# One decode-layer kernel: two input-projection stages merged into one that prepares each block of x once

### What is the reference?

```python
mod = silu(c) @ ada_w + ada_b
shift, scale, gate = split(mod, 3)
h = rmsnorm(x, norm_w) * (1 + scale) + shift        # x: 2048 x 1024
z = h @ w_in                                        # w_in: 1024 x 1952
q_lat = rmsnorm(z[:, 0:256], q_norm_w)              # latent columns, 0:416
ckv   = rmsnorm(z[:, 256:384], kv_norm_w)
kr    = rope(z[:, 384:416], pos)
g_att = z[:, 416:928]                               # gate columns
u     = z[:, 928:1440]                              # pool columns
g_pool= z[:, 1440:1952]
# pool branch: four groups of 128 columns, windows 2, 4, 8, 16 over the rows
pooled = window_sum(u) / count - u
y = (pooled @ w_pool + b_pool) * pool_scale * silu(g_pool)
```

### Which lines change?

The latent and mix stages become one. All 1952 columns of w_in are held as high and low parts. Their raw values are loaded in ten pieces, at the end of the modulation stage, into the place of the low part, and each piece is split in the first step of the merged stage: high parts on ScalarE, low parts by turns on VectorE and GpSimd. A block of x is loaded and prepared once. x, h32, `ps_z`, `ps_a`, `ps_y`, the latent rows and the gate rows have one buffer each, the pooled and mixed values share one, and the high and low parts of h have three slots of 128 rows for two blocks of a pair. The odd block of a pair is prepared first. The rms of x and of the latents is made on GpSimd by a power of -0.5 in place of a square root on ScalarE and a reciprocal on VectorE. The samples come at the end: the high part of their h lies in weight columns 0 to 7 and the low part in 32 to 39 of one tile, so that two matmuls in place of three serve a chunk, and two row groups of the result are added. The loops over the steps are written out instead of being loops of the program. The removed stages are those shown above; the modulation stage no longer loads or splits the latent columns. The core of the diff, added code above all:

```diff
-        dve.tensor_scalar(xt[:, b, :], xt[:, b, :], rstd[:, bass.ds(n, 1)], None, ALU.mult).then_inc(x_scaled, 1)
+
+    T = 2 * P
+    NS = S // T
+    proj = Map(nc, after_lat)
+    w_hi_at = proj.at
+    w_hi = proj("w_hi", [P, KC, DIN], F32R)
+    w_lo_at = proj.at
+    w_lo = proj("w_lo", [P, KC, DIN], F32R)
+    w_raw = Map(nc, w_lo_at)("w_raw", [P, KC, DIN], F32)
+    hb_at = proj.at
+    hb = [proj("h_hi", [P, KC, 3, P], F32R), proj("h_lo", [P, KC, 3, P], F32R)]
+    x_at = proj.at
+    xt = proj("x_rows", [P, D], F32)
+    h32_at = proj.at
+    h32 = proj("h32", [P, D], F32)
+    u_ext = proj("u_ext", [P, NG, PREV + T], F32)
+    win = proj("win", [P, 2, 2, PREV + T], F32)
+    pooled_at = proj.at
+    pooled = proj("pooled", [P, NG, T], F32)
+    mixed = pooled
+    x_first = Map(nc, pooled_at)("x_rows_first", [P, D], F32)
+    gate_p_at = proj.at
+    gate_p = proj("gate_p", [P, NG, T], F32)
+    gate_a_at = proj.at
...
+    x_stat = proj("x_stat", [P, 2, 2], F32)
+    stat = proj("lat_stat", [P, 2, 2], F32)
...
+    NX = 2 * NS
+    columns = []
+    for g in range(NG):
+        columns += [(LA + OFF_U + g * P, P), (LA + OFF_GP + g * P, P)]
+    columns += [(0, LA), (LA, DATT)]
+    W_LAT, W_GA = 2 * NG, 2 * NG + 1
+    w_cols = [slice(at, at + n) for at, n in columns]
+    w_in_sem = [stage_semaphore(nc, cross_sems, f"w_in{j}") for j in range(len(columns))]
+
+    def x_block(m):
+        return 2 * (m // 2) + 1 - m % 2
+
+    def x_tile(m):
+        return x_first if m == 1 else xt
+
+    def square_x(act, m, before):
+        act.wait_ge(x_in[m % 2], 16 * (m // 2 + 1))
+        if m >= 2:
+            act.wait_ge(x_rs_ready, m - 1)
+        if m >= 1:
+            act.wait_ge(x_squared, m)
+        if before:
+            act.wait_ge(before[0], before[1])
+        act.activation(junk[:], x_tile(m)[:], ACT.Square, accum_out=x_stat[:, m % 2, 0:1]).then_inc(x_squared, 1)
+
+    def rms_x(pool, m):
+        pool.wait_ge(x_squared, m + 1)
+        if m >= 2:
+            pool.wait_ge(x_scaled, m - 1)
+        pool.tensor_scalar(x_stat[:, m % 2, 0:1], x_stat[:, m % 2, 0:1], D * EPS, None, ALU.add).then_inc(x_eps, 1)
+        pool.wait_ge(x_eps, m + 1)
+        pool.tensor_tensor(x_stat[:, m % 2, 1:2], x_stat[:, m % 2, 0:1], half[:, 0:1], ALU.pow).then_inc(x_rs_ready, 1)
+
+    def scale_x(dve, m):
+        dve.wait_ge(x_rs_ready, m + 1)
+        dve.tensor_scalar(x_tile(m)[:], x_tile(m)[:], x_stat[:, m % 2, 1:2], float(D) ** 0.5, ALU.mult, ALU.mult).then_inc(x_scaled, 1)
 
...
@@ -234,15 +267,16 @@
                     sp.wait_ge(ada_used, k - NA + 1)
                 sp.dma_start(ada[:, k % NA, :], ada_rows[:, k, :]).then_inc(ada_in[k % NA], 16)
                 if k == NA - 1:
-                    sp.dma_start(wa_raw[:], w_in[:, :, 0:LA]).then_inc(wa_in, 16)
...
+            for j, cols in enumerate(w_cols):
+                sp.dma_start(w_raw[:, :, cols], w_in[:, :, cols]).then_inc(w_in_sem[j], 16)
...
-            for b in range(2):
-                sp.dma_start(xt[:, b, :], x_blocks[:, b, :]).then_inc(x_in[b], 16)
+            def load_x(m):
+                sp.wait_ge(x_turned, 1 if m == 2 else m)
+                sp.dma_start(xt[:].unsqueeze(1), x_blocks[:, x_block(m):x_block(m) + 1, :]).then_inc(x_in[m % 2], 16)
+
...
+            def weights_high(j):
+                act.wait_ge(w_in_sem[j], 16)
+                act.activation(w_hi[:, :, w_cols[j]], w_raw[:, :, w_cols[j]], ACT.Copy).then_inc(w_hi_ready, 1)
+
+            def h_high(m):
+                s = m // 2
+                slot = 0 if m % 2 else 1 + s % 2
+                act.wait_ge(h_ready, m + 1)
+                if m % 2 and s >= 1:
+                    act.wait_ge(a_done, 2 * s - 1)
+                if m % 2 == 0 and s >= 2:
+                    act.wait_ge(a_done, 2 * s - 2)
+                act.activation(hb[0][:, :, slot, :], h32[:].rearrange("p (c s) -> p c s", c=KC), ACT.Copy).then_inc(h_hi, 1)
...
+                act.activation(gate_a[:], ps_a[:], ACT.Silu).then_inc(a_kept, 1)
+
+            h_high(0)
+            weights_high(0)
+            h_high(1)
+            weights_high(1)
+            for s in range(NS):
+                n = 2 * s
+                more = s + 1 < NS
+                if s:
+                    keep_gate(n - 1)
+                else:
+                    weights_high(2)
+                    weights_high(3)
+                keep_u(s, 0)
+                if s:
+                    keep_lat(n - 1)
+                else:
+                    square_x(act, 2, None)
+                    weights_high(4)
+                    weights_high(5)
+                if more:
+                    h_high(2 * s + 2)
+                    square_x(act, 2 * s + 3, (ss_ready, 2 * s) if s else None)
+                keep_u(s, 1)
+                if not s:
+                    weights_high(6)
+                    weights_high(7)
+                keep_u(s, 2)
+                if not s:
+                    weights_high(W_LAT)
+                if 2 * s + 4 < NX:
+                    square_x(act, 2 * s + 4, None)
+                keep_u(s, 3)
+                if not s:
+                    weights_high(W_GA)
+                lat_squares(n)
+                keep_gate(n)
+                if more:
+                    h_high(2 * s + 3)
+                lat_squares(n + 1)
+                keep_lat(n)
+            keep_gate(NB - 1)
...
+            def weights_low(j):
+                pool.wait_ge(w_hi_ready, j + 1)
+                pool.tensor_tensor(w_lo[:, :, w_cols[j]], w_raw[:, :, w_cols[j]], w_hi[:, :, w_cols[j]].bitcast(F32),
+                                   ALU.subtract).then_inc(w_lo_pool, 1)
+
+            def h_low(m):
+                s = m // 2
+                slot = 0 if m % 2 else 1 + s % 2
+                pool.wait_ge(h_hi, m + 1)
+                pool.tensor_tensor(hb[1][:, :, slot, :], h32[:].rearrange("p (c s) -> p c s", c=KC),
+                                   hb[0][:, :, slot, :].bitcast(F32), ALU.subtract).then_inc(h_lo, 1)
...
+            def lat_rms(n):
+                pool.wait_ge(ss_ready, n + 1)
+                if n:
+                    pool.wait_ge(lat_ready, n)
+                pool.tensor_scalar(stat[:, 0, 0:1], stat[:, 0, 0:1], QL * EPS, None, ALU.add)
+                pool.tensor_scalar(stat[:, 0, 1:2], stat[:, 0, 1:2], KVL * EPS, None, ALU.add).then_inc(lat_eps, 1)
+                pool.wait_ge(lat_eps, n + 1)
+                pool.tensor_tensor(stat[:, 1, :], stat[:, 0, :], half[:], ALU.pow).then_inc(lat_rs_ready, 1)
+
...
             pool.memset(u_ext[:], 0.0).then_inc(halo_ready, NG)
-            for b in range(2):
-                h_low(0, 0, b)
-            peeled(pool, HALF, lambda i: [body(2 * i + e, e) for e in range(2)])
+            h_low(0)
+            h_low(1)
+            weights_low(1)
+            weights_low(3)
+            for s in range(NS):
+                n = 2 * s
+                more = s + 1 < NS
+                if not s:
+                    weights_low(5)
+                window(s, 0)
+                if not s:
+                    rms_x(pool, 2)
+                if more:
+                    h_low(2 * s + 2)
+                    rms_x(pool, 2 * s + 3)
+                else:
+                    pool.wait_ge(x_turned, NX)
+                    pool.memset(hsp[:].bitcast(F32), 0.0).then_inc(hs_zero, 1)
+                if not s:
+                    weights_low(7)
+                window(s, 1)
+                window(s, 2)
+                if not s:
+                    weights_low(W_GA)
+                if 2 * s + 4 < NX:
+                    rms_x(pool, 2 * s + 4)
+                window(s, 3)
+                lat_rms(n)
+                if more:
+                    h_low(2 * s + 3)
+                lat_rms(n + 1)
...
+            def weights_low(j):
+                dve.wait_ge(w_hi_ready, j + 1)
+                dve.tensor_tensor(w_lo[:, :, w_cols[j]], w_raw[:, :, w_cols[j]], w_hi[:, :, w_cols[j]].bitcast(F32),
+                                  ALU.subtract).then_inc(w_lo_dve, 1)
...
+            def h_values(m):
+                dve.wait_ge(x_turned, m + 1)
+                if m:
+                    dve.wait_ge(h_lo, m)
+                else:
+                    dve.wait_ge(mod_out, 16)
                 for c in range(KC):
                     last = dve.tensor_scalar(h32[:, c * P:(c + 1) * P], ps_x[:, c // 4, (c % 4) * P:(c % 4 + 1) * P],
                                              coef_a[:, c, DB:NC], coef_b[:, c, DB:NC], ALU.mult, ALU.add)
...
+                                         in1=kn_w[:], op0=ALU.mult, op1=ALU.mult).then_inc(lat_ready, 1)
+
             h_values(0)
-            keep_samples(1)
+            weights_low(0)
             h_values(1)
-            keep_samples(2)
-            dve.wait_ge(tab_in, 32)
-            peeled(dve, HALF, lambda i: [body(2 * i + e, e) for e in range(2)])
+            weights_low(2)
+            dve.wait_ge(tab_in, 64)
```

(258 more changed lines are left out.)

570 lines of the change are left out of this document (118 added, 452 removed).

### What does the profiler show before the change?

How to read it: one execution, slowest core, us unless ns; L and a number is a source line. 1 busy time by engine, 2 the same in 40 slices (tenths; PEclk the granted TensorE clock), 3 DMA queues, 4 the chain that set the end, 5 groups by cost and what they waited for, 6 DMA issues and landing times. The chain is left out here.

```text
span 1616.8 us, 24423 instructions
## 1 busy us (share of the span) xinstructions
PE 1483.7 (92%) x8584; PEld 1236.4 (76%) x8584; DVE 780.6 (48%) x1594; ACT 651.9 (40%) x1296; POOL 493.5 (31%) x423
## 2 busy tenths in 40 slices
PE   7787799999999589999999999999848999999997
PEld 1487689999998467777777787877627888888886
DVE  0587532223321677766676767664252333333333
ACT  0255322222110556565666666666631222222221
POOL 0355523232221524343443434343331111111100
PEclk9899899999999799999999999999957999999999
DMA  9243221111101200000000000000065144434310
GB/s 367 94 126 110 84 87 53 53 53 52 58 27 47 52 1 11 11 8 12 8 12 8 14 4 14 7 7 11 15 244 181 60 157 156 155 122 146 124 60 28
DMA packets 71502, 114.70 MB, mean 71 GB/s; under 512 B 33236, under 2 KB 50548, under 8 KB 69205
## 3 DMA queue, kind: packets, MB, share of 16 engines
q1 hardware_dynamic: 58782, 70.73, 13.8%
q0 software_dynamic: 3456, 27.26, 4.6%
q10 hardware_dynamic: 9168, 15.50, 2.7%
HBM read 90.95 MB, written 22.77 MB: 70 GB/s over the span
## 5 line engine op out<-in xcount | busy, mean ns | idle before, releaser
L1177 POOL TENSOR_TENSOR pt_lo<-pt,pt_hi 128x512 fp32r<-128x512 f32 (+2 forms) x160 | 171.1, 1069 | 262.3 <-ACT pt_hi L1082 261.9
L1081 ACT ACTIVATE pt<-att_ps_s 128x512 f32<-128x512 f32 (+1 forms) x320 | 170.2, 532 | 150.9 <-PE att_ps_s L1351 85.3
L1237 DVE TENSOR_REDUCE mx<-att_ps_p 128x1 f32<-128x512 f32 (+2 forms) x300 | 177.2, 606 | 91.7 <-PE att_ps_p L1321 71.4
L1082 ACT ACTIVATE pt_hi<-att_ps_s 128x512 fp32r<-128x512 f32 (+1 forms) x320 | 169.2, 529 | 0.0
L1248 DVE TENSOR_TENSOR pt_lo<-pt,pt_hi 128x512 fp32r<-128x512 f32 (+1 forms) x160 | 120.2, 751 | 93.0 <-ACT pt_hi L1082 91.2
L107 PE MATMUL mix_ps_u<-mix_h_hi,wb_hi 128*128 128x256 f32 x512 | 146.2, 285 | 0.0
L109 PE MATMUL mix_ps_u<-mix_h_hi,wb_lo 128*128 128x256 f32 x512 | 144.9, 283 | 0.0
L108 PE MATMUL mix_ps_u<-mix_h_lo,wb_hi 128*128 128x256 f32 x512 | 144.9, 283 | 0.0
L107 PE MATMUL att_ps_o<-pt_hi,v_hi 128*128 128x512 f32 (+1 forms) x320 | 126.9, 397 | 9.3 <-DVE pt_lo L1248 8.5
L107 PE MATMUL out_ps_y<-wo_hi,mixed_hi 128*128 128x512 f32 x256 | 119.4, 466 | 2.6 <-POOL mixed_lo L1938 2.6
L1349 PE MATMUL att_ps_s<-q_hi,k_hi 97*128 97x512 f32 (+1 forms) x320 | 120.3, 376 | 1.6 <-issue 1.6
(11 more groups left out here) (348 smaller groups left out, 3316.2 us busy)
## 6 DMA issues: line engine op xcount, KB each, us to landing
ada<-in_ada_w_dram SPq DMA_DIRECT2D x8, 1536.0 KB, 15.1
lat_x<-in_x_prompt_dram SPq DMA_DIRECT2D x16, 512.0 KB, 4.3
mix_x<-in_x_prompt_dram SPq DMA_DIRECT2D x16, 512.0 KB, 3.7
x_rows<-in_x_prompt_dram SPq DMA_DIRECT2D x16, 512.0 KB
out_dram<-y ACTq DMA_DIRECT2D x16, 512.0 KB, 2.7
lat_wraw<-in_w_in_dram POOLq DMA_DIRECT2D x8, 768.0 KB
gate_att_scratch<-gate_a SPq DMA_DIRECT2D x16, 256.0 KB, 2.0
pool_scratch<-mixed SPq DMA_DIRECT2D x32, 128.0 KB, 2.0
```

Of the source, the lines that this page charges most:

```text
L1081: act.activation(pt[:, k % 2, 0:n], ps_s[:, k % 2, 0:n], ACT.Exp, scale=SCALE)
L1082: act.activation(ph[0][:, k % 4, 0:n], ps_s[:, k % 2, 0:n], ACT.Exp, scale=SCALE).then_inc(exp_done, 1)
L1177: pool.tensor_tensor(ph[1][:, k % 4, 0:n], pt[:, k % 2, 0:n], ph[0][:, k % 4, 0:n].bitcast(F32), ALU.subtract).then_inc(p_lo_ready[1], 1)
L1237: dve.tensor_reduce(mx[:, I % 2, r, c:c + 1], chunk_bank(g, n)[:, 0:width], AX.X, ALU.max).then_inc(chunk_read, 1)
```

### What were the times without the change?

| | us |
|---|---|
| median of 3 runs | 1618.17 |
| lowest, highest | 1617.62, 1657.11 |
| span of the profiled execution | 1616.8 |
| PE busy in the span | 1483.7 |
| DVE busy | 780.6 |
| ACT busy | 651.9 |
| POOL busy | 493.5 |

### What was predicted before the run?

TensorE was taken to bound the merged steps: groups start at 86, then 370 + 15 + 8 to 479, samples 14, rows 5, about 498 against 523; with 4 more, 29 or 30 us saved: 1588 us, between 1566 and 1610.

### Faster or slower?

| | before | after |
|---|---|---|
| median of five runs, us | 1617.62 | 1590.87 |
| lowest, us | 1604.96 | 1587.73 |
| span of the profiled execution, us | 1616.8 | 1597.9 |
| first query projection of the attention stage, us | 534.0 | 509.3 |
| TensorE busy in the span, us | 1483.7 | 1461.9 |

A forecast was written before the change was run, and what follows sets the result against it.

The forecast's parts named there:

- Merged steps bound by TensorE: Merged stage: 37 us per pair grows by 8.5 for latent matmuls and 0.7 for turns, some 46 us, 370 for eight.
- allowance for single buffers: Later merged steps: may lose 1 us each to single-buffered x and ps_y, entered as 8 us in the sum.
- groups of pool columns at 86 us: Front of the merged stage: the column groups start at 86 us, before counting 4 us from the earlier modulation weights.
- 4 us of earlier modulation weights: Modulation stage: its weights come earlier, which adds 4 us to the saving.
- serial preparation of two blocks: Front: one h32 buffer makes the first two block preparations serial, about 14 us for both.
- delay of the modulation's store behind the weights: Front: the store queues behind 8 MB of weights and the first preparation waits for it; 8 us allowed.
- First step, 15 us of stall: First merged step: GpSimd's extra work ahead of the window and block statistics stalls it by 15 us.
- wait for the low part of the gate columns: First merged step: GpSimd also makes this low part, 4096 elements, 9.6 us, ahead of window and block statistics.
- Samples 14 us, last rows 5: End of the merged stage: sample matmuls take 14 us instead of 20, and the last rows out 5.
- The sum: Whole changed part: ends at about 498 us instead of near 523; with 4 us more, 29 or 30 us saved.
- The way to the other side: Every merged step: TensorE waits 8 us on single-buffered preparation, 64 in all, giving about 1652 us; slower was given 0.05.

### Why the prediction held, and which of its terms did not

**The main cause.** The kernel got faster because the latent stage and the head of the mix stage went: from the modulation's coefficients to the first pool columns it took 159.6 us before and takes 24.9 now, 134.7 less, and the coefficients themselves come 10.8 us earlier. It got faster by only 24.7 us at the start of attention, 26.75 in the medians, because 104.2 us came back in the eight steps and 16.6 behind them, where the samples now stand. Of the 104.2 us, 26.75 are waits and low clock of the first step alone; the other 77 are above all the latent matmuls, 9.5 us in each of eight steps. The old stage had hidden most of their time under the preparation of x; in the merged step nothing hides it. Two runs show this: with two of three latent products left out, the old stage ended 11.2 us earlier, with a lower clock in it, while the merged kernel reached attention 46.0 us earlier, 1.1 of them in front of the steps.

**Merged steps bound by TensorE, 46 us each and up to 1 us of waits.** They last 47.20 us, in this kernel and in the two runs that changed only the store's queue or the first step, but for another reason than was said. TensorE has no wait from 152 us to the end of the samples, so the allowance for single buffers was wrong. The matmul of 416 columns had been put at 0.18 us from the differences of durations; with two of three left out the step lost 0.191 us for each, and 24 of them take 4.74 us from the first to the next tile's first, 0.198 each, which adds 0.9 us to a step; the old step, taken as 37, is 37.4. These errors, about 1 us each way, cancelled.

**Front, groups of pool columns at 86 us, 82 with the 4 us of earlier modulation weights.** They start at 78.1. The serial preparation of two blocks, put at 14 us, takes 13.4, from 64.7 to 78.1. The delay of the modulation's store behind the weights was real and was put at 8 us: issued from ScalarE's queue it was waited for 7.5 us less after its issue and the groups started 6.1 us earlier. From the coefficients to the groups it takes 24.9 us in all, where 22 had been put. The larger miss is in the modulation stage, from which 4 us were expected for fewer bytes ahead of it. Its coefficients come 10.8 us earlier. The last matmul of that stage starts at 50.9 in place of 52.4 us, so fewer bytes explain at most 1.5, and in the merged kernel with the store moved these matmuls end at 52.9 us, as late as before. Most of the rest is the split of the latent columns, which the merged kernel has elsewhere: beside GpSimd's low part VectorE took 5.67 us for two scalings of x, and the additions of the bias stood behind them. With that split put behind the scalings in the old kernel, they took 1.40 us and the coefficients came 7.3 us earlier. No run separates the 3.5 us that are left; the merged kernel starts the two scalings at 47.05 us, and that run at 51.13.

**First step, 15 us of stall.** It lasts 73.95 us against 47.20 of a later one, 26.75 more. This is the term that was sized worst. The wait for the low part of the gate columns was found: GpSimd takes 8.8 us for it, put at 9.6, and TensorE waits 10.5 for the mixed values behind it:

```profile
L577 POOL TENSOR_TENSOR w_lo<-w_raw,w_hi 128x4096 fp32r<-128x4096 f32 x1 | 8.8, 8818 | 8.0 <-ACT w_hi L481 8.0
```

What was left out is a wait of 8.4 us for the third block of x, whose square stood on ScalarE behind the first group and whose power stood on GpSimd behind a split and a window, and the granted clock behind each wait. Some 20 matmuls at the head of the first pool group started 0.21 us apart, 16 at the head of the second as well, and 10 at the head of the first gate group 0.43, where a later step has 0.12 and 0.23. That is the lower of the two levels, 1.2 GHz in place of 2.4, each time after TensorE had stood idle, for 8.6, 8.4 and 10.5 us. Two neighbours of the first group:

```profile
80.16 0.42 PE L107 MATMUL proj_ps_u<-h_hi,w_hi 128*128 128x256 f32 x1
80.37 0.41 PE L108 MATMUL proj_ps_u<-h_lo,w_hi 128*128 128x256 f32 x1
```

TensorE: Matmul & The Clock Gate in the Trainium skill (The HAM clock gate) says that idling throttles the array and activity releases it, and these rows agree. The two waits inside the step are 18.9 us, and the low clock some 7 (an estimate, from how much longer these three groups and the turns of the third block took than in a later step). With another order in the first step, and the low part of the gate columns on VectorE, it took 57.5 us and attention started 16.3 us earlier.

**Samples 14 us, last rows 5.** The samples' matmuls run from 481.35 to 495.7, 14.4 us. Attention starts 28.7 us after the last step against 12.1 before, so the end grew by 16.6.

**The sum.** 29 or 30 us were forecast and the medians differ by 26.75, 1590.87 us against 1588. The total is better than its terms. The groups were to start at 82 us and start at 78.1, 4 earlier; the first step took 12 us more than was put; the seven later ones took 328.65 us, 2 less. So the last step was to end near 475 us and ended at 480.7, and attention starts 24.7 us earlier where 29 were forecast. That the medians come to 26.75 is the work of the code behind, which is the same in both kernels and varies by more than that. The mechanism, a TensorE-bound step that takes in the latent matmuls, was right; that the time fell within 3 us of the forecast is in part luck.

**The way to the other side, 8 us of waiting in each step through the single buffers,** did not come about. After the first step no wait of TensorE is left in the merged loop. GpSimd, which would have set such a wait, is busy for 9.29 us of 20 between 160 and 180 us.

### What carries over to other kernels?

Before merging a stage bound by latency into one bound by TensorE, price its matmuls at the full interval at which they will follow one another, not by the time the old stage took: what an old stage hides is not saved when the stage goes. Then write out the first pass of the merged loop in program order, engine by engine, with one-time work such as weight splits in it, since the steady step says nothing of it. Stores that a later stage waits for should not be issued behind bulk loads on the same queue.

### What did the runs show of the hardware?

VectorE can be held by GpSimd far beyond its own time. The scaling of 128x1024 values in SBUF, one input tensor, took from 740 to 5003 ns in the kernel before:

```profile
L180 DVE TENSOR_SCALAR lat_x<-lat_x,rstd x16: 740/931/5003, 53.9 to 171.2; 128x1024 f32<-128x1024 f32 x16
```

An addition of 128x64 values with two inputs in SBUF took 0.22 us in the kernel before, with GpSimd idle. In the old kernel with the split of the latent columns put behind the scalings it took 5.60 us: it began beside a 7.19 us subtraction on GpSimd, from 55.68 to 62.87, and ended with it. A product of the same size with one input in PSUM, beside the same subtraction, took 0.22 us. First the row of before, then two of that run:

```profile
64.64 0.22 DVE L314 TENSOR_TENSOR hs<-hs,coef_b 128x64 f32<-128x64 f32 x1
```

```profile
57.09 0.22 DVE L313 TENSOR_TENSOR hs<-mod_ps_t,coef_a 128x64 f32<-128x64 f32 x1
57.35 5.60 DVE L315 TENSOR_TENSOR hs<-hs,coef_b 128x64 f32<-128x64 f32 x1
```

It goes the other way too: with the low part of the gate columns on VectorE, an addition of 128x1 values on GpSimd, 0.22 us in the later steps, took 4.29 us and ended with VectorE's two-input subtraction of 4096 values in each partition, which took 4.42. GPSIMD Engine Reference in the Trainium skill (its table of specifications) says that GpSimd's SBUF interfaces are shared with VectorE, with contention for instructions in a two-port mode or with two SBUF inputs. The rows of the addition and of the product agree; whether the scaling ran in a two-port mode no row shows.

A store of 108 KB (9 rows of 3072 values) issued behind weight loads on SyncE's queue was waited for until 12.4 us after its issue, and from ScalarE's queue, with the same loads under way, until 4.9 us after it. DMA: Bandwidth & Descriptors in the Trainium skill (Queues, rings and completion order) says that each of the two engines owns a ring on each DMA engine and that descriptors are taken in the order of the ring, which fits both numbers.
